# First attention of a two-model chain: three half-buffers for the modulation weights, and six divisions on GpSimd

**Trace summary.** How to read it: one execution, slowest core, us unless ns; L and a number is a source line. 1 busy time by engine, 2 the same in 40 slices (tenths; PEclk the granted TensorE clock), 3 DMA queues, 4 the chain that set the end, 5 groups by cost and what they waited for, 6 DMA issues and landing times.

```text
span 963.7 us, 19488 instructions
## 1 busy us (share of the span) xinstructions
PE 930.4 (97%) x7681; PEld 874.4 (91%) x7681; DVE 760.3 (79%) x1138; ACT 485.1 (50%) x722; POOL 42.3 (4%) x59
## 2 busy tenths in 40 slices
PE   5897999999999999999999999999999999999997
PEld 2774699999999998988999999999988999999997
DVE  2675869998599988885899886999985799985832
ACT  4554766454423575564755442336655655543432
POOL 0401010000000010000100000003000100000001
PEclk9997999999999999999999999999999999999999
DMA  9994683999479969292279992997866259991911
GB/s 330 380 376 141 241 279 104 318 316 310 174 281 355 339 226 327 89 301 93 89 233 300 333 311 101 378 358 239 255 187 202 91 168 320 312 333 61 388 47 66
DMA packets 147474, 234.95 MB, mean 244 GB/s; under 512 B 6746, under 2 KB 78082, under 8 KB 147410
## 3 DMA queue, kind: packets, MB, share of 16 engines
q1 hardware_dynamic: 145296, 230.87, 69.9%
q0 software_dynamic: 1408, 2.62, 1.0%
q10 hardware_dynamic: 706, 0.58, 0.3%
HBM read 230.73 MB, written 1.05 MB: 241 GB/s over the span
## 4 chain that ended last, share of the span: by engine, by line
PE 79%; DVE 8%; DMA 5%; ACT 3%; issue 2%; POOL 1%; SPq 0%; ACTq 0%; DVEq 0%; POOLq 0%
PE M L1786 20%; PE M L1787 19%; PE M L1788 19%; DMA ADA<-in_ada_w 2%; DVE WL L1102 2%; DVE ACC L1119 2%; PE AUX L1954 2%; PE AUX L1921 1%; DMA RAW<-in_w_down 1%; PE AUX L2421 1%; PE M L1810 1%; PE M L1804 1%; PE M L1806 1%; POOL SQS L647 1%; PE AUX L1853 1%
## 5 line engine op out<-in xcount | busy, mean ns | idle before, releaser
L685 ACT ACTIVATE WH<-RAW 128x2048 fp32r<-128x2048 f32 x135 | 257.4, 1914 | 230.5 <-DMA RAW<-in_w_down 72.2
L1786 PE MATMUL M<-XH,WH 128*128 128x256 f32 x1264 | 360.8, 285 | 0.7 <-DVE XL L1737 0.7
L1787 PE MATMUL M<-XL,WH 128*128 128x256 f32 x1264 | 357.6, 283 | 0.0
L1788 PE MATMUL M<-XH,WL 128*128 128x256 f32 x1264 | 357.5, 283 | 0.0
L1102 DVE TENSOR_TENSOR WL<-RAW,WH 128x2048 fp32r<-128x2048 f32 x135 | 308.6, 2293 | 43.7 <-ACT WH L685 43.3
L1786 PEld LDWEIGHTS M<-XH,WH 128*128 128x128 f32 x1264 | 242.4, 192 | 6.3 <-issue 5.8
L1787 PEld LDWEIGHTS M<-XL,WH 128*128 128x128 f32 x1264 | 242.5, 192 | 0.1
L1788 PEld LDWEIGHTS M<-XH,WL 128*128 128x128 f32 x1264 | 242.4, 192 | 0.0
L1119 DVE SCALAR_TENSOR_TENSOR ACC<-ADA,COND,ACC 128x512 f32<-128x512 f32 x203 | 152.5, 751 | 6.9
L1786 PE MATMUL M<-MH,WH 128*128 (+1 forms) x528 | 150.6, 285 | 2.0 <-DVE WL L1102 1.5
L1787 PE MATMUL M<-ML,WH 128*128 (+1 forms) x528 | 149.5, 283 | 0.0
(11 more groups left out here) (340 smaller groups left out, 1254.9 us busy)
## 6 DMA issues: line engine op xcount, KB each, us to landing
ADA<-in_ada_w SPq DMA_DIRECT2D x72, 1024.0 KB, 7.0
RAW<-in_w_gate SPq DMA_DIRECT2D x44, 512.0 KB, 6.2
RAW<-in_w_up SPq DMA_DIRECT2D x44, 512.0 KB, 7.5
RAW<-in_w_down SPq DMA_DIRECT2D x44, 512.0 KB, 7.7
RAW<-in_w_ffn_in SPq DMA_DIRECT2D x44, 512.0 KB, 6.9
RAW<-in_wqkv_b SPq DMA_DIRECT2D x24, 512.0 KB, 5.4
RAW<-in_w_ffn_out SPq DMA_DIRECT2D x22, 512.0 KB, 7.3
RAW<-in_w_in SPq DMA_DIRECT2D x16, 512.0 KB, 6.8
```

The lines of the kernel that those rows point to most:

```text
L685: act.activation(WH[:, s, :], RAW[:, s, :], ACT.Copy).then_inc(h_ready, 1)
L1786: pe.matmul(out_ap, wh, xh, start=start, stop=False, skip_group_check=True)
L1787: pe.matmul(out_ap, wh, xl, start=False, stop=False, skip_group_check=True)
L1788: return pe.matmul(out_ap, wl, xh, start=False, stop=stop, skip_group_check=True)
```

**Starting point.**

| | before |
|---|---|
| median of 3 runs | 961.13 us (960.46 to 966.09) |
| profiled execution, its time / its span | 965.51 / 963.7 us |
| PE, DVE, ACT, POOL busy | 930.4, 760.3, 485.1, 42.3 us |
| chain that ended last | PE 79%, DVE 8%, DMA 5%, ACT 3%, POOL 1% |
| mean granted clock of TensorE | 0.989 |
| HBM read, over the span | 230.73 MB, 241 GB/s |
| 78.0 to 84.4 us: granted clock, DMA share | 0.52, 0.09 |
| 84.4 to 96.0 us: granted clock, DMA share | 0.83, 0.78 |

**Reference program.**

```python
cond = silu(c)
mod = cond @ ada_w[i] + ada_b[i]
sh1, sc1, g1, sh2, sc2, g2 = split(mod, 6)
h = rmsnorm(x, norm1_g) * (1 + sc1) + sh1
q, k, v = split(h @ w_qkv)
q, k = rope(rmsnorm(q, q_gain)), rope(rmsnorm(k, k_gain))
s = where(valid, q @ k.T * HEAD_DIM ** -0.5, -inf)       # two blocks of 128 queries
p = softmax(concat([s, sink]))[..., :-1]                 # the sink only enters the sum
x = x + g1 * ((p @ v) @ w_o)
h = rmsnorm(x, norm2_g) * (1 + sc2) + sh2
x = x + g2 * ((silu(h @ w_gate) * (h @ w_up)) @ w_down)
...
```

**Patch.** Modulation blocks 5 to 9 go through three half-buffers in turn: the two halves of `ADA` and `SPARE`, which is the memory of `TMP`, free between the first norm and the second. The loads of blocks 6 to 9 are interleaved in the queue with the remaining squares of `w_o`. For pairs 0, 2, 3, 4, 5 and 6 the division is two instructions on GpSimd, for both heads at once, with the reciprocals broadcast along the rows; pairs 1 and 7 stay on VectorE. The query means of tiles 5 to 8 are taken ahead of the first turn, with their sums in another place of PSUM, and the root of their sums goes ahead of the first copy. The first turn waits for the exponentials of pair 1 only before its second head. The last product with the values stands ahead of two groups of the output product instead of between them.

```diff
--- before.py
+++ after.py
@@ -93,7 +93,8 @@
 QA_GROUPS = [[0], [1, 2, 3, 4], [5, 6, 7, 8]]
 QA_ROWS = [8, 0, 1, 2, 3, 4, 5, 6, 7]
 QA_PRODUCT = [0, 0, 1, 2, 3, 4, 5, 6, 7]
-QA_SUMS = [0, 2, 5]
+POOL_DIVIDES = [0, 2, 3, 4, 5, 6]
+QA_SUMS = [0, 2, 6]
 
 
 
@@ -308,6 +309,7 @@
         FIRST = [AB4[:, 1, 0:T + 2], AB4[:, 2, 0:T + 2], MB[:, 0, 0:T + 2], MB[:, 1, 0:T + 2]]
         FIRST_BIAS = [AB4[:, 1:3, T], MB[:, 0:2, T]]
 
+        SPARE = TMP[:, :, :].rearrange("p (t a) n -> p t (a n)", a=2)
         ON_SUMS = [AUX[:, 5, 32:34], AUX[:, 1, 0:2]]
         ON_SPREAD = [AUX[:, 4, :], AUX[:, 0, :]]
         GN_SPREAD = [AUX[:, q, :] for q in (6, 7, 4, 5)]
@@ -425,6 +427,10 @@
 
             return AB4[:, 1:3, :] if b == 1 else MB[:, 2 * (b % 2):2 * (b % 2) + 2, :]
 
+        def divided(b):
+
+            return sum(2 if k in POOL_DIVIDES else 4 for k in range(b))
+
         def unscaled(n, j):
 
             return (KT + 1) * (n - 1) + j + 2
@@ -434,6 +440,16 @@
 
         def landed_by(base, k, i):
             return 32 * ((base + k) // 4 + 1 - (slot(base, k) == 2)) + 32 * i
+
+        def ada_place(b, h):
+
+            if b < len(EARLY):
+                return EARLY[b][:, 4 * h:4 * h + 4, :], early_landed[b][h], 16
+            if b == len(EARLY) or b >= ON_PE:
+                return ADA[:, h, :, :], a_landed[h], 16 * (1 if b < ON_PE else b - 5)
+            n = 2 * (b - 5) + h
+            place = SPARE if n % 3 == 2 else ADA[:, n % 3, :, :]
+            return place, early_landed[1][0] if n % 3 == 2 else a_landed[n % 3], 16 * (n // 3 + 2)
 
         def summed(b, kt):
 
@@ -479,11 +495,18 @@
                         sp.wait_ge(tap_done, 4)
                     if b == len(EARLY):
                         sp.wait_ge(a_rows, 5 + h)
-                    elif b <= ON_PE:
+                    elif b == 5:
+                        sp.wait_ge(a_rows, 9 + h)
+                    elif b == 6 and h == 0:
+                        sp.wait_ge(xin_ready, KT)
+                    elif b < ON_PE:
+                        sp.wait_ge(a_rows, 2 * (b - 5) + h + 8)
+                    elif b == ON_PE:
                         sp.wait_ge(a_rows, 2 * (b - 1) + h + 1)
                     else:
                         sp.wait_ge(a_chain, summed(b - 1, 4 * h + 4) + 8 * i)
-                    sp.dma_start(ADA[:, h, :, :], src[:, 4 * h:4 * h + 4, bass.ds(col, 512)]).then_inc(a_landed[h], 16)
+                    place, loaded, _ = ada_place(b, h)
+                    sp.dma_start(place, src[:, 4 * h:4 * h + 4, bass.ds(col, 512)]).then_inc(loaded, 16)
 
             def ada_block(b):
                 ada_load(ada_src[b // 12], 512 * (b % 12), b)
@@ -590,10 +613,11 @@
             load_square(U0["qkv_a"], 4, qkv_a_src, 512, 1)
             load_square(U0["wo_a"], 0, wo_a_src, 0)
             ada_block(5)
+            ada_block(6)
             for k in range(1, 4):
                 load_square(U0["wo_a"], k, wo_a_src, 512 * (k // 2))
-            for b in range(6, 11):
-                ada_block(b)
+                ada_block(6 + k)
+            ada_block(10)
             feed_forward(0)
 
 
@@ -646,9 +670,17 @@
                     pool.wait_ge(sq_sum, 4 * (n - 1) + j - 1)
                     pool.tensor_tensor(SQS[:, :], SQS[:, :], TMP[:, j, :], ALU.add).then_inc(sq_sum, 1)
 
-            pool.wait_ge(masks_ready, 2)
-            pool.wait_ge(qa_std, 3)
-            pool.tensor_tensor(QRS[:, 2, :], QSTD[:, 2, :], HALF_ROOT[:, :], ALU.pow).then_inc(qa_rs, 1)
+            for b in POOL_DIVIDES:
+                pool.wait_ge(sa_r, b + 1)
+                shares = SM[:, b % 2, 5, :].rearrange("p (e k) -> p k e", k=2)
+                for blk, lo, hi in ((0, 0, P), (1, P, 3 * P)):
+                    rows = PR[:, b % 2, :, lo:hi]
+                    share = shares[:, blk, :].unsqueeze(2).to_broadcast([P, 2, hi - lo])
+                    pool.tensor_tensor(rows, rows, share, ALU.mult).then_inc(sa_pn, 1)
+                if b == 0:
+                    pool.wait_ge(masks_ready, 2)
+                    pool.wait_ge(qa_std, 3)
+                    pool.tensor_tensor(QRS[:, 2, :], QSTD[:, 2, :], HALF_ROOT[:, :], ALU.pow).then_inc(qa_rs, 1)
             for n in range(1, 5):
                 square_sum(n)
             pool.wait_ge(w_used, U0["w_in"])
@@ -900,6 +932,7 @@
             qa_take(7)
             qa_take(8)
             sa_exp(1)
+            qa_roots(2)
             for b in range(8):
                 if b > 0:
                     attn_high(b - 1)
@@ -908,8 +941,6 @@
                     if b >= 2:
                         act.wait_ge(sa_o, b - 1)
                     act.activation(PT[:, b % 2, e, :], AB4[:, e, 0:384], ACT.Copy).then_inc(sa_ptc, 1)
-                if b == 0:
-                    qa_roots(2)
                 if b + 2 < 8:
                     sa_exp(b + 2)
                 if b == 6:
@@ -1108,7 +1139,7 @@
                     w = EARLY[0][:, kt, :]
                     scale = COND[:, KT * second + kt:KT * second + kt + 1]
                     if kt % 4 == 0:
-                        dve.wait_ge(a_landed[kt // 4], 16 * (b + 1 - len(EARLY)) + 16 * i)
+                        dve.wait_ge(a_landed[kt // 4], ada_place(b, kt // 4)[2] + 16 * i)
                     if kt == 0:
                         dve.wait_ge(acc_turned, b + i)
                         if b == ON_PE:
@@ -1517,7 +1548,11 @@
                 dve.wait_ge(sa_e, b + 1)
                 dve.tensor_tensor(SM[:, p, 4, :], RS_SUM[:, p, :], SM[:, p, 3, :], ALU.add).then_inc(sa_t, 1)
                 dve.wait_ge(sa_t, b + 1)
+                if b >= 1:
+                    dve.wait_ge(sa_pn, divided(b if b not in POOL_DIVIDES else b - 1))
                 dve.reciprocal(SM[:, p, 5, :], SM[:, p, 4, :]).then_inc(sa_r, 1)
+                if b in POOL_DIVIDES:
+                    return
                 dve.wait_ge(sa_r, b + 1)
                 for e in range(2):
                     for blk, lo, hi in ((0, 0, P), (1, P, 3 * P)):
@@ -1907,18 +1942,17 @@
 
             def ada_rows(b, h):
 
-                if b < len(EARLY):
-                    pe.wait_ge(early_landed[b][h], 16)
-                else:
-                    pe.wait_ge(a_landed[h], 16 * (b + 1 - len(EARLY)))
+                w, loaded, landing = ada_place(b, h)
+                pe.wait_ge(loaded, landing)
                 if h == 0 and b > 0:
                     pe.wait_ge(acc_turned, b)
+                    if b == 6:
+                        pe.wait_ge(qa_std, 3)
                     if b == 2 or b in [fold[0] for fold in FOLDS]:
                         pe.wait_ge(mod_ready, b)
-                w = EARLY[b if b < len(EARLY) else 0]
                 for kt in range(4 * h, 4 * h + 4):
                     c = slice(32 * (kt % 4), 32 * (kt % 4) + 32)
-                    mm = pe.matmul(SUMS[c, :], COND[:, kt:kt + 1].to_broadcast([P, 32]), w[:, kt, :], start=h == 0, stop=h == 1,
+                    mm = pe.matmul(SUMS[c, :], COND[:, kt:kt + 1].to_broadcast([P, 32]), w[:, kt - 4 * h, :], start=h == 0, stop=h == 1,
                                    skip_group_check=True)
                 mm.then_inc(a_rows, 1)
 
@@ -2056,6 +2090,8 @@
                 pe.wait_ge(qa_sq, i + 1)
                 if i == first and g == 1:
                     pe.wait_ge(vc_ready, ROW_TILES)
+                elif i == first and g == 2:
+                    pe.wait_ge(acc_turned, 6)
                 at = 4 * (i - first)
                 token_means(AUX[:, QA_SUMS[g], at:at + 4], QSQ[:, i % 4, :], BLK[:, 0:P:HD], i == first, True).then_inc(qa_ssq, 1)
 
@@ -2154,10 +2190,10 @@
                 mm.then_inc(sa_s, 1)
 
             def sa_turn(b):
-                if b == 0:
-                    pe.wait_ge(sa_p, 8)
                 for e in range(2):
-                    pe.wait_ge(sa_pn, 4 * b + 2 * e + 2)
+                    if b == 0 and e == 1:
+                        pe.wait_ge(sa_p, 6)
+                    pe.wait_ge(sa_pn, divided(b + 1) if b in POOL_DIVIDES else divided(b) + 2 * e + 2)
                     if b >= 1:
                         pe.wait_ge(sa_ptc, 2 * (b - 1) + e + 1)
                     for blk in range(3):
@@ -2170,7 +2206,7 @@
                 if b >= 1:
                     pe.wait_ge(xin_ready, KT + b)
                 else:
-                    pe.wait_ge(qa_std, 3)
+                    pe.wait_ge(sa_p, 8)
                 pe.wait_ge(sa_ptc, 2 * b + 2)
                 outs = [AUX[HD * e:HD * e + HD, 4, :] for e in range(2)]
                 for e in range(2):
@@ -2211,17 +2247,17 @@
                     sa_rows(b - 1)
                 if b == 7:
                     out_first(0)
-                sa_turn(b)
                 if b == 0:
                     for i in range(5, 9):
                         qa_mean(i)
+                sa_turn(b)
                 if b in (2, 6):
                     fold_reduce(1 + b // 4)
                 elif b in (0, 1, 3, 5):
                     ada_block(6 + (b + 1) // 2)
```

(2 more changed lines are left out.)

**Outcome.** The kernel now needs 0.7% less time.

The changed kernel takes 955.92 us (median of 8 runs, 954.92 to 957.8) against 962.05 us for the kernel before beside it: the ratio is 0.993, with a 95% interval of 0.9913 to 0.9947. In a later measurement it was 0.9927 (0.991 to 0.9944). The profiled execution of after took 955.46 us. That of before (965.51 us) lay 3.5 us above its median, so the two traces differ by more, 10.1 us of span, than the medians, 6.1 us.

What follows compares the result with a forecast made beforehand. Between about 74 and 117 us no engine is full; the round of head pairs through TensorE, VectorE and ScalarE stops twice. 961.1 - 7 + 2 is about 956, less about 1: 955 us, 950 to 960 8 times in 10.

Steps and rivals of the forecast that it cites:

- The moved means: Query means ahead of the first turn: 4.7 us leave the path if the clock holds; block 6 ends near 79.8.
- The third half-buffer: Modulation block 7: second half asked for near 79, 5.2 to 7.1 us to land, end near 87 instead of 94.2.
- its own 5.2 to 7.1 us for the transfer: Block 7's second half: time its weights need to land once asked for, 5.2 to 7.1 us.
- GpSimd's division: Attention pairs: about 2.9 us a pair against VectorE's 1.3; 1.5 us lost at restart, about half a microsecond more by round's end.
- The sum: Whole kernel: 961.1 - 7 + 2 is about 956, less about 1, giving 955 us.
- the 1 us for faster scores and turns: Attention: scores and turns run faster at the full clock, about 1 us less.
- The strongest way to the other side: Attention: GpSimd's division ends all six pairs' waits and slows VectorE, 1.6 us and more a pair, eating the gain: 964 us.
- the granted clock alone makes the gain: Attention, rival from the experiments: with only the means moved, nearly the whole gain, 955.5 to 957 us; no chance given.

**Why the prediction was right, and which of its sizes were off.**

The forecast was 955 us within 950 to 960; measured were 955.92 us, from 962.05. The main cause is the one that it named: TensorE no longer stands still, nor runs at half its clock, between the first turn and the end of modulation block 7. Block 7 ended at 94.22 us before and at 84.98 after. It took both halves of the cure: with two half-buffers restored alone the kernel took 960.67 us (a ratio to the kernel before of 0.9972, 0.9955 to 0.9988), with the query means put back behind the first turn alone 960.62 us (0.9975, 0.9961 to 0.999), so each gave back about three fifths of the 0.7%. With the division on VectorE, on one chip, the means alone came to 0.9951 (0.9934 to 0.9968) and means and buffers together to 0.9899 (0.9873 to 0.9924). On two chips this kernel without the division on GpSimd took 953.73 and 955.12 us, so that division brought nothing.

- **The moved means.** The step said that moving the means, with the clock holding, takes 4.7 us off the path and lets block 6 end near 79.8. Block 6 ended at 79.57 instead of 84.28, 4.71 us earlier. The two parts are as forecast: the means filled time in which TensorE had waited for the exponentials, and the granted clock of 78.0 to 84.4 us rose from 0.52 to 1.00. With the means moved, but two half-buffers and all divisions on VectorE, the kernel took 958.84 us.
- **The third half-buffer.** The step said that block 7's second half would be asked for near 79 and block 7 end near 87. It was asked for at 78.76, as said. The transfer took 5.12 us instead of 7.90, and the products ran at the full clock, so block 7 ended at 84.98. The gain at this place was mis-sized: 9.2 us in the two traces, not 7, because the step took the slow end of its own 5.2 to 7.1 us for the transfer. Little of the gain is the earlier request, which lies only half a block of products (about 0.9 us) ahead of where the moved means alone had put it. More is the shorter transfer: with two half-buffers it took 7.56 to 8.04 us in each trace. Before, the block's first half was still on its way (TensorE got it at 88.04); in the changed kernel it had been asked for at 63.84. That the two halves held each other up is the likely reason; no run shows it by itself.
- **GpSimd's division.** The step priced a pair at 2.9 us from GpSimd's additions of 256 elements (0.98 us), and took 2 us off the gain. This term was mis-sized too. A pair took 1.61 us: per element that is 2.1 ns, where the row it came from had 3.8 ns. A few long additions draw that row's mean up: in the same trace the additions took 0.73 to 1.82 us, 0.75 in the median. In the two traces the lead over the kernel before shrank from 9.8 us at the turn of pair 2 to 8.6 us at pair 3, where TensorE waited 1.86 us for GpSimd, and was back at 9.4 us by pair 7. The Trainium skill, page "GPSIMD Engine Reference", section "3.1 Elementwise — side-by-side cycle accounting", gives about 2.6 cycles per element for an operation with two inputs, at 1.2 GHz; an estimate from that page is 768 x 2.6 / 1.2 = 1.66 us a pair, and the trace's 1.61 us agrees. By the same estimate an addition of 256 elements would take 0.55 us, and there the trace has 0.75 in the median.
- **The sum.** 961.1 - 7 + 2 - 1 came out at 955 with the gain too small and the loss too large; the 1 us for faster scores and turns was about 0.5 (2.03 us from the end of block 7 to the turn of pair 2, instead of 2.55). What balanced them is that the sum took a gain from one profiled execution and subtracted it from a median. That execution took 965.51 us, 3.5 us above the median of its kernel; the traces differ by 10.1 us, the medians by 6.1 to 6.9 us. The kernel before varies with the clock that it is granted: of 24 executions on one chip the three with a mean of 0.985 took 964.6 to 965.6 us, the three with 0.991 or 0.992 took 959.8 to 960.5 us. The profiled one, at 0.989, is longer than its clock alone would have it; why stays open. So the mechanism was right, and that the sum came within 1 us was luck.
- **The strongest way to the other side** was that GpSimd's division would end every wait of its six pairs. It ended two waits of TensorE in the attention, 2.3 us in all, its slowing of VectorE came to about 1.5 us over five of them, and on one chip the kernel with it took 955.9 us and without it 955.12 us, inside both intervals. It could not eat the gain.

A rival was that the granted clock alone makes the gain, through the moved means. It fell: with the means moved, but two half-buffers and VectorE's division, block 7 still waited 1.71 and 1.99 us for its two halves, the granted clock of 84.4 to 96 us was 0.85, and the kernel took 958.84 us where the buffers on the same chip brought it to 953.73. The two parts work on one stretch of stops; whichever is left out, stops of 1.6 to 2.6 us stay, and the clock fell behind them in each of the three traces. How much of the gain is the waits and how much the clock was not measured apart. The rows give an estimate: in the trace before, the means, block 6 and block 7's second half took 2.97, 3.64 and 1.94 us instead of 1.84, 1.93 and 1.06, which is 3.7 of the 9.2 us.

Still open: the 0.7 us that the two traces drift apart behind the attention, and whether the division on GpSimd costs up to 2 us, as the ratios 0.993 with it and 0.9899 without it, from two separate measurements, had it, or nothing. The kernel with the means moved took 958.84 us with the division on VectorE and 960.67 us with it on GpSimd, both with two half-buffers, which leans to a cost.

**What to carry to other kernels.**

Look for the transfer on the chain of waits, and ask which use of a buffer lets it be issued: one more half-buffer let it be issued half a block of products earlier, with the other half already loaded. It was worth 5.1 us (958.84 to 953.73 us, with the means moved and the division on VectorE), where the two waits that it shortened were 3.7 us, of which 0.5 stayed: behind the stops of TensorE the clock was lower too. Fill the rest of the stop with independent work that stood behind it in the same queue. An engine that is busy but ends no long wait need not be relieved: moving VectorE's division away gained nothing.

**What the runs showed of the hardware that was not expected.**

Small instructions of VectorE took longer while GpSimd divided. The forecast had a slower VectorE only in its strongest way to the other side. Groups of DVE, 78 to 125 us, in the changed kernel and then in the first run with all divisions on VectorE:

```profile
L1524 DVE TENSOR_REDUCE SM<-M 128x2 f32<-128x512 f32 x5 | 3.4, 679 | 0.0
...
L1172 DVE COPY PART<-ACC 128x16 f32<-128x16 f32 x5 | 1.9, 376 | 0.2
...
L1538 DVE TENSOR_TENSOR SM<-SM,QRS 128x4 f32<-128x4 f32 x5 | 1.3, 254 | 0.2
```

```profile
L1516 DVE TENSOR_REDUCE SM<-M 128x2 f32<-128x512 f32 x5 | 3.4, 681 | 0.0
...
L1164 DVE COPY PART<-ACC 128x16 f32<-128x16 f32 x5 | 0.9, 175 | 0.2
...
L1530 DVE TENSOR_TENSOR SM<-SM,QRS 128x4 f32<-128x4 f32 x5 | 0.8, 163 | 0.2
```

The copy of 16 elements takes 376 ns instead of 175 in the mean, the product of four 254 instead of 163, and the maxima stay the same. In the timeline the long ones are those that meet a division: a copy at 85.88 us took 0.65 us while GpSimd divided from 84.89 to 86.49. In the other trace of the changed kernel only one of the five copies met one, and their mean was 221 ns. The Trainium skill, page "SBUF — State Buffer", section "Who interferes with whom", says that VectorE and GpSimd share a pair of SBUF ports, that copies and operations with two inputs in SBUF can be held up by it, and that reductions are not; the trace agrees for the copy and the product. For the reductions it shows nothing, since these maxima read scores that lie in PSUM. It is 1.5 us of VectorE's time here. The five divisions that fall into this stretch had relieved VectorE of 5.1 us: its multiplications by the reciprocals took 2.0 us for 8 instead of 7.1 us for 28.
